# Moving the first exponentials, the head norm steps and the odd copies in the attention stages of a two-block transformer kernel

### What does this kernel compute?

```python
def swa_mixer(z, q_gain, k_gain, sinks, rel_bias):        # 8 heads, 2 key heads
    q = qk_norm(zq, q_gain); k = qk_norm(zk, k_gain)
    # logits = q k / sqrt(dh) + bias in a band of 128, a sink column, softmax, times v
    ...

def nsa_mixer(z, q_gain, k_gains, cmp_pos, cmp_w1, cmp_w2, rel_bias):
    q = qk_norm(zq, q_gain)
    # 1: attention to 15 compressed blocks
    k_c = qk_norm(compress(zkc, ...), k_gains[0]); v_c = compress(zvc, ...)
    e = jnp.exp(logits - jnp.max(logits, axis=-1, keepdims=True)) * cmp_ok
    p_cmp = e / jnp.maximum(jnp.sum(e, axis=-1, keepdims=True), TINY)
    o_cmp = einsum(p_cmp, v_c)
    # 2: selected blocks (all of them at 256 tokens), 3: a window of 512
    k_s = qk_norm(zks, k_gains[1]); k_w = qk_norm(zkw, k_gains[2])
    gate = jax.nn.sigmoid(zg)
    return gate0 * o_cmp + gate1 * o_slc + gate2 * o_win
...
mixed = jnp.concatenate([o_c, o_d], axis=-1) @ cd_w_out
```

### What was edited?

Five edits in the order of instructions; no instruction is added or removed (one merged row of copies falls apart in two), and the lists of PE, POOL and SP stay as they are.

1. `Attention.scalar` (all attentions): where `soon` holds, ACT does `copy_odd` of duo i-2 ahead of the rounding of the pair that closed, instead of behind it. This changes steps 3, 4, 5, 8 and 12 of the sparse layer, two steps of the forgetting attention, one of the latent and one of the dilated attention. `soon` becomes a method so that ACT can ask it too, and `parts` is handed on.
2. The exponentials of duo 0 move from m == 21 to m == 20, ahead of the copies of the product's last piece.
3. Sums and epsilon of the last two key norms on DVE move from m == 20 (in the product) to step 1, behind that step's bias work; their root on ACT moves from m == 21 to step 1, behind the exponentials.
4. `scale_twice` on DVE moves from step 1 to step 2, behind that step's bias work.
5. The compressed softmax on DVE moves a step later: lines 3428 to 3430 from step 2 to 3, lines 3434 to 3436 from 3 to 4, lines 3440 to 3442 from 4 to 5; the gates (lines 3438 and 3439) stay at step 4. Its two exponentials on ACT move from step 2 to 3.

```diff
+    def soon(self, i, parts):
+        d = self.duo_at(i)
+        return d >= 0 and (self.apart(d) or i < self.duos and not parts)
...
     def scalar(self, act, i, parts=()):            # Attention
...
+        if self.soon(i, parts):
+            copy_odd(self.duo_at(i))
         d = self.duo_at(i - 1)
         if self.closes(d):
             ...
             act.activation(k.act_hi[:, self.first_tile + tile], self.mixed(tile), ACT.Copy)...
         d = self.duo_at(i)
-        if d >= 0:
+        if d >= 0 and not self.soon(i, parts):
             copy_odd(d)
         if i < self.duos and i % G == G - 1:
             exponentials(i // G)
...
             ins.then_inc(self.key_placed.sem, 1)   # Sparse.scalar, m == 20
+            self.att.scalar(act, 0)
         if m == 21:
             self.square(act, 4, 24, 26)
-            self.att.scalar(act, 0)
+
+    def step_scalar(self, act, i):
+
+        T = self.TILE
+        if i == 1:
             act.wait_ge(*self.summed.after(4))
             x = self.rs[:, :, 24:30]
             self.k.act.done(act, act.activation(x, x, ACT.Ln))
             act.activation(x, x, ACT.Exp, scale=-0.5).then_inc(self.rooted.sem, 1)
-
-    def step_scalar(self, act, i):
-
-        T = self.TILE
         if i == 2:
             self.place(act, 8, 3, T["k1"], "nsa_k1")
             self.place(act, 9, 0, T["k2"], "nsa_k2")
+        if i == 3:
             act.wait_ge(*self.shifted.after(1))
...
+        if i == 1:                                  # Sparse.step_vector
             dve.wait_ge(*self.squared.after(5))
             self.sums(dve, 24, 26)
             self.sums(dve, 28, 30, 128)
             k.dve.done(dve, dve.memset(self.rs[:, :, 26:28], 1.0))
             self.add_eps(dve, 24, 30)
...
-        if i == 1:
+        if i == 2:
             dve.wait_ge(*self.rooted.after(4))
             self.scale_twice(dve, 24, 26, 0)
             self.scale_twice(dve, 28, 30, S).then_inc(self.scaled.sem, 1)
-        if i == 2:
+        if i == 3:
             neg = small[:, CNEG:CNEG + 32].rearrange("p (t c) -> p t c", t=TT)[:, :, 0:C]
...
-        if i == 3:
+        if i == 4:
             dve.wait_ge(*self.exps.after(1))
...
-        if i == 4:
             k.dve.done(dve, dve.tensor_scalar(self.gates, self.gates, 1.0, None, ALU.add))
             k.dve.done(dve, dve.reciprocal(self.gates, self.gates))
+        if i == 5:
             k.dve.done(dve, dve.reciprocal(smf, smf))
```

More of the change, by code:

```diff
@@ L1539, in tensor @@
             scores(i)
-        soon = d >= 0 and (self.apart(d) or i < self.duos and not parts)
+        soon = self.soon(i, parts)
         if soon:
@@ L1614, in vector, with scalar @@
             factors(d // G)
-    def scalar(self, act, i):
+    def scalar(self, act, i, parts=()):
         k, G = self.k, self.G
@@ L1747, in _ @@
         for i in range(begun, att.steps):
-            att.scalar(act, i)
+            att.scalar(act, i, (parts_at or {}).get(i, ()))
             if side:
@@ L3009, in vector, with scalar @@
             self.second.vector(dve, i - self.shift)
-    def scalar(self, act, i):
-        self.first.scalar(act, i)
+    def scalar(self, act, i, parts=()):
+        self.first.scalar(act, i, parts)
         if i >= self.shift:
-            self.second.scalar(act, i - self.shift)
+            self.second.scalar(act, i - self.shift, parts)
     def late_tile(self, e):
@@ L3403, in vector @@
             ins.then_inc(self.vblk_made.sem, 1)
[L3404 to L3408, removed]
     def first_vector(self, dve, i):
@@ L3420, in step_vector @@
         if i == 1:
+            dve.wait_ge(*self.squared.after(5))
+            self.sums(dve, 24, 26)
+            self.sums(dve, 28, 30, 128)
+            k.dve.done(dve, dve.memset(self.rs[:, :, 26:28], 1.0))
+            self.add_eps(dve, 24, 30)
+        if i == 2:
             dve.wait_ge(*self.rooted.after(4))
```

### What does the profiler show before the change?

One profiled execution on the slowest core, in us unless ns is written; L12 is line 12 of the kernel. 1 busy time (PEld: TensorE's weight loads), 2 busy tenths in 40 slices (PEclk: granted clock), 3 DMA queues, 4 the chain that ended last, 5 costly groups with the idle time before them and its releaser, 6 DMA issues.

```text
span 1630.3 us, 25016 instructions
## 1 busy us (share of the span) xinstructions
PE 1599.5 (98%) x9172; PEld 1367.7 (84%) x9172; DVE 1123.3 (69%) x1788; ACT 942.7 (58%) x1534; POOL 123.8 (8%) x183
## 2 busy tenths in 40 slices
PE   7999999999999999999999899999999999899999
PEld 7887888898788888888888688888888888688887
DVE  5956666787776668766667577667766765677666
ACT  5556555568765556555557565556555565665554
POOL 1612000000000000000003400000000001510000
PEclk9999999999999999999999999999999999999999
DMA  9333464673346553655754046565564674035642
GB/s 337 126 129 104 164 223 157 215 279 130 130 155 213 173 193 131 219 189 197 254 171 156 1 155 202 184 200 187 169 217 163 232 237 171 1 117 195 224 162 102
DMA packets 216790, 283.95 MB, mean 174 GB/s; under 512 B 8329, under 2 KB 152713, under 8 KB 216713
## 3 DMA queue, kind: packets, MB, share of 16 engines
q1 hardware_dynamic: 216330, 282.72, 51.3%
q10 hardware_dynamic: 382, 0.20, 0.0%
HBM read 281.81 MB, written 1.09 MB: 174 GB/s over the span
## 4 chain that ended last, share of the span: by engine, by line
PE 87%; DVE 6%; ACT 3%; POOL 1%; issue 1%; ACTq 0%; DVEq 0%
PE banks L1121 27%; PE banks L1122 13%; PE banks L836 12%; PE banks L837 12%; PE banks L838 11%; PE banks L1486 1%; PE banks L1530 1%; PE banks L1510 1%; PE banks L959 1%; PE banks L1173 1%; PE banks L1880 1%; PE banks L1169 1%; PE banks L761 1%; DVE ring_kept L385 1%; PE banks L1170 1%
## 5 line engine op out<-in xcount | busy, mean ns | idle before, releaser
L1121 PE MATMUL banks<-act_both,ring 128*128 128x512 f32 x1008 | 350.1, 390 | 0.0
L1121 PE MATMUL banks<-act_both,ring_kept 128*128 128x512 f32 x1008 | 350.0, 390 | 0.0
L1122 PE MATMUL banks<-act_both,ring 128*128 128x256 f32 x1008 | 278.5, 276 | 0.0
L1122 PE MATMUL banks<-act_both,ring_kept 128*128 128x256 f32 x1008 | 278.5, 276 | 0.0
L1240 ACT ACTIVATE normed<-banks 128x512 f32<-128x512 f32 x132 | 78.7, 596 | 255.0 <-PE banks L1122 254.9
L1121 PEld LDWEIGHTS banks<-act_both,ring_kept 128*128 128x128 f32 x1008 | 189.2, 188 | 40.1
L1121 PEld LDWEIGHTS banks<-act_both,ring 128*128 128x128 f32 x1008 | 189.2, 188 | 39.8
L836 PE MATMUL banks<-ffn_down_hi,ffn_hidden_both 128*128 128x512 f32 x504 | 197.5, 392 | 0.0
L837 PE MATMUL banks<-ffn_down_lo,ffn_hidden_both 128*128 128x512 f32 x504 | 197.5, 392 | 0.0
L838 PE MATMUL banks<-ffn_down_hi,ffn_hidden_both 128*128 128x512 f32 x504 | 196.0, 389 | 0.0
L1122 PEld LDWEIGHTS banks<-act_both,ring_kept 128*128 128x128 f32 x1008 | 189.2, 188 | 2.2
(11 more groups left out here) (448 smaller groups left out, 2865.6 us busy)
## 6 DMA issues: line engine op xcount, KB each, us to landing
weight_slots<-in_ffn_w SPq DMA_DIRECT2D x44, 1024.0 KB, 7.5
weight_slots<-in_ffn_w_gate SPq DMA_DIRECT2D x44, 1024.0 KB, 5.2
weight_slots<-in_ffn_w_up SPq DMA_DIRECT2D x44, 1024.0 KB, 7.8
weight_slots<-in_ffn_w_down SPq DMA_DIRECT2D x88, 512.0 KB, 8.3
weight_slots<-in_ffn_w SPq DMA_DIRECT2D x44, 512.0 KB, 8.4
weight_slots<-in_ev_w_in SPq DMA_DIRECT2D x6, 2048.0 KB, 14.0
weight_slots<-in_od_w_in SPq DMA_DIRECT2D x5, 2048.0 KB, 10.1
weight_slots<-in_ab_w_in SPq DMA_DIRECT2D x4, 2048.0 KB, 9.0
```

Source lines behind the costliest of these rows:

```text
L1121: pe.matmul(bank, k.hi(n)[:, q, :], k.act_both[:, q], start=q == 0, stop=False, skip_group_check=True)
L1122: return pe.matmul(bank[:, 0:S], k.lo(n)[:, q, :], k.act_hi[:, q, :], start=False, stop=q == KD - 1, skip_group_check=True)
```

### What were the times without the change?

| what | before |
|---|---|
| median of three runs | 1631.53 us |
| the profiled execution's own time | 1632.0 us |
| its span, first to last instruction | 1630.3 us |
| PE busy | 1599.5 us (98%) |
| DVE / ACT / POOL busy | 1123.3 (69%) / 942.7 (58%) / 123.8 us (8%) |
| mean granted clock of PE | 0.998 of full speed |

### What happened to the run time?

New time over old: 1.0019, so close to no change.

The changed kernel took 1635.55 us (median of 9 runs, 1634.27 to 1636.73), the kernel before, run beside it, 1632.23 (1631.42 to 1633.15): ratio 1.0019, 95% interval 1.0011 to 1.0027. That is 3.3 us more (by the interval 1.8 to 4.4) where 1.5 were forecast. 1635.55 lies inside the stated range of 1629.5 to 1636.5, but outside the forecast's own, 1631.5 to 1635.0; 0.7 of the 2.55 us between 1633.0 and it is the kernel before itself, which stood at 1631.53 when the forecast was made. The profile taken after is one execution: the mean granted clock of the nine runs lies between 0.995 and 0.998, and that of the profiled one is 0.996. In the profiles the own time is 1635.32 against 1632.0 and the span 1633.6 against 1630.3.

The account below looks back on a forecast made before the run. PE was taken to bound the kernel, with DVE nearly full from 1386.9 to 1400. Terms +2.3 (step 6 later), -0.7 (step 9), -0.1 (other attentions) gave +1.5: 1631.53 to 1633.0 us, own range 1631.5 to 1635.0, stated range 1629.5 to 1636.5.

Parts of the forecast that it names:

- First exponentials, sums: Sparse steps 1 and 2: PE's first transposes at 1378.93, wait 0.74 instead of 2.12; odd transposes 1.68 earlier, new wait 0.9.
- Scaling, and its 1.83: Step 2: DVE's scaling behind bias work still takes 1.83; key transposes 1.78 later at 1385.45, PE idle 3.6 us.
- the 0.5 more: Step 2: by the port-lock rule the scaling could wait for one more POOL instruction, making the sum 0.5 larger.
- the largest term: Step 2: the scaling behind the bias work, with key transposes 1.78 later and everything of step 3 behind them on PE.
- 1.28 of work "still to do": Three softmax logits operations on DVE, moved from step 2 to 3, add 1.28 to 1.78: DVE 3.06 behind.
- Later steps: Steps 3 to 6: DVE stays 3.06 behind, L385 at 1399.58, softmax transposes at 1399.7, step 6 at 1400.2, 2.3 later.
- Odd copies: Waits for ACT before step 6 go but DVE's delay uses that up; step 9 gains 0.7, other attentions 0.1.
- The clock: Sparse layer: one fall to half clock at about 1383.7, back at 1390.5; PE some 5 us at half clock, not 6.4.
- the bound of 1.8: Lower bound: clock stays at 2.4 GHz, events 1.3 earlier and step 3 another 0.5; total -0.3 instead of +1.5.
- rival C: Second clock fall from waits in steps 4 and 5, slowing step 6: price 3.2, 1636.2 us; chance 0.18.
- A: As a rival: the clock stays up throughout the sparse layer, -0.3, 1631.2 us; chance 0.20.
- B: Sparse layer: all PE-side gains kept, key transposes wait for nothing of weight, -7.8, 1623.7 us; chance 0.05.

Follow-up runs that it names:

- e1: Kernel before with only the odd copies moved ahead of rounding on ACT in every attention: 1630.23 us, ratio 0.9989.
- e11: Changed kernel with the compressed softmax put back to its old steps, plus thirteen idle matmuls (three at step 2's start, ten ahead of the scaled-keys wait): 1630.48 us, ratio 0.9987.
- e7: Kernel before with the odd copies moved and eight idle matmuls at the start of the sparse layer's step 2: 1629.63 us, ratio 0.9986.
- e5: Changed kernel with idle matmuls early in the sparse layer, three at step 2's start and ten ahead of the scaled-keys wait: 1633.01 us, ratio 1.0007.
- e9: Kernel before with the odd copies moved and the compressed softmax one step later: 1633.85 us, ratio 1.0006.
- e8: Changed kernel with step 2's four scaling multiplications ahead of the bias additions instead of behind them: 1635.37 us, ratio 1.0016.
- e6: Changed kernel with idle matmuls only in step 5, six ahead of the odd transposes and three ahead of the softmax transposes: 1634.78 us, ratio 1.0013.
- e2: Changed kernel without the odd copies moved, so only the sparse layer's new order: 1636.03 us, ratio 1.0022.
- e10: Changed kernel with the compressed softmax put back to its old steps, all else as changed: 1634.51 us, ratio 1.0007.
- e4: Kernel before with eight idle matmuls of 128x512 on PE at the start of the sparse layer's step 2: 1631.47 us, ratio 0.9995.

### Why the prediction came out as it did

The difference from A to the end is +2.89 us, and the runs divide it: odd copies -0.82 before step 6 and -0.84 behind it (e1); scaling and exponentials +0.67 (e11 - e7); softmax +1.55 (e5 - e11); first stretch at half clock +0.91, as it costs 1.56 here (after - e5) and 0.65 with the old order (e1 - e7); second stretch +1.42 (233.02 - 231.60). Without the 0.84 and the 1.42 these are step 6's +2.31. They are differences along one row of kernels, one execution each, and must close; that e9 - e1 gives 1.54 for the softmax is a second measurement of one of them. The medians along the same row (before, e1, e7, e11, e5, after) give -2.0, -0.6, +0.9, +2.5 and +2.5; the fourth is above the profiles' 1.50 because the clock falls in most of e5's other executions. How the loss parts between softmax and clock is good to some 0.6 only: the 0.62 of e5's last two operations counts as the softmax's here, and 0.53 of it is not there in the changed kernel, so that by this estimate its first stretch costs 2.1 rather than 1.56 against e5, and the softmax 1.0.

- **First exponentials, sums.** Right. With the 0.41 of A taken off, PE's first transposes came at 1378.94 (forecast 1378.93) with a wait of 0.76 (0.74), the odd transposes at 1381.32 (1381.32). The wait of these was 0.15, not 0.9, because the scores ahead of them ran at half clock already.
- **Scaling, and its 1.83.** Right in time: the key transposes at 1385.47 (1385.45). The multiplications took 1.83 again, as forecast, and a wait for POOL is part of that figure. Single instructions, in ns from the shortest over the median to the longest, before and after:

```profile
L3344 DVE TENSOR_TENSOR normed<-layer,cd_rs x6: 411/416/828, 1349.0 to 1382.0; 128x256 f32<-128x256 f32 x6
L3353 DVE TENSOR_TENSOR normed<-layer,cd_rs x4: 411/414/829, 1384.0 to 1385.4; 128x256 f32<-128x256 f32 x4
```

In both kernels three of the four took 0.41 us and one 0.83; the other two of before's six lie in the product, where POOL is idle, and took 0.42. So about 0.4 for POOL was inside the 1.83 already, and the 0.5 more that the prediction weighed did not come here; in e8, where all four ran beside POOL, 0.43 did. It fits the exclusive lock of the Trainium skill ("SBUF — State Buffer", section "SBUF: two separate sides"), and so do e8's 2.26 and the last two softmax operations of e5. Calling the scaling the largest term was wrong at full clock: there its place costs 0.67 and the softmax's 1.55, which the prediction carried only as 1.28 of work "still to do".
- **Later steps.** Right: L385 at 1399.57 (1399.58), the softmax transposes at 1399.70 (1399.7) after a wait of 0.67 (0.8), step 6 at 1400.17 (1400.2). That it fits to 0.03 us is partly luck: in e6, where the instructions are the same up to step 5, step 4's transposes came 0.57 later after A (15.98 against 15.41), as the half clock there lasted beyond 1390.5.
- **Odd copies.** Right: 0.7 forecast for step 9, 0.84 measured behind step 6. What goes before step 6 lay in step 6's time. The 0.1 of the other attentions can't be told from scatter.
- **The clock: the step that failed.** The first fall was in the sum, in time and price not far off: it came at 1379.66 instead of in the long idle time, but the work that it slowed until 1385.88 stood in front of a wait, and the bound of 1.8 for a clock that stays up was 1.56 (e5), or 2.1 by the estimate above. In the profiled executions of e2, e6, e8 and e10 it came in the long idle time, at 1383.5 to 1384.6 (forecast 1383.7). After 1390.5 the sum took the clock as full. Instead it fell again at 1400.17, and that 1.42 is nearly all that the sum lacks of the 2.89. This is rival C, with the right place, half its price (1.42 for 3.2), and a wrong condition: it was to decide from softmax transposes later than 1400.5, and came with 1399.70. The price was wrong because the stretch lasted 3.36 us and not 6.4; in e8 and e9 it did last 6.4 and 6.8.
- **Rivals A and B.** Neither: the clock fell twice, and the keys were waited for. What A's -0.3 describes is e5's profiled execution, its fastest, with the clock at 1.00: -0.11 (254.73 from A to the end against 254.84).

Not settled: what made the first fall come after an idle time of 0.76 us in the changed kernel's profiled execution, since in those of e2, e6, e8 and e10, with the same idle time, it came only at 1383.5 to 1384.6. The second fall followed more and longer waits in steps 4 and 5 and was absent where idle matmuls filled them (e6). What decides whether it comes stays open: the mean clocks say that the executions of e5, e9 and e10 differ in how long they run at half clock, and only the profiled ones show where.

### What carries over to other kernels?

Before work on a nearly full engine is moved later, look at the idle time that it fills now: the three first softmax operations cost nothing where DVE waited for PE, and with the rest of the softmax 1.5 us one step on. Look also at what runs beside it in the new place: 0.6 of this was two operations that took longer beside POOL. A stretch at half clock costs what ends last there, not half of its busy time (0.7 us of an apparent 3.2), but new waits just ahead of a stretch that PE fills can bring the clock down there (1.4 us in the changed kernel, 2.4 in e9). Forecast the parts of a change apart: here one part alone was worth 2.0 us, and the rest lost more than that.

### What did the runs show of the chip beyond what was expected?

Executions of one program differ in whether the granted clock falls: eight of e7's eleven had a mean of 1.000 and took 1628.97 to 1629.82, three had 0.999 and took 1631.54 to 1631.72. Eight idle matmuls of 128x512, 2.11 us in the place of 2.12 us of waiting, kept the clock at 1.00 in the profiled executions of e4 and e7, and cost nothing that the time shows.
